# Decay rows of the delta rule turned once and spread by rounded products, units of two heads over both tiles

## Chip, cores and metric

One core of one Trainium2 chip runs the kernel in one launch. The metric is the device time of one execution in microseconds (us), median of three runs; lower is better. The engines are named as in the profile: PE (TensorE, matmuls), DVE (VectorE), ACT (ScalarE), POOL (GpSimd), and SP (SyncE, which issues nearly all DMAs).

## What is computed

Two blocks follow one another on 256 tokens of width 1024, in float32. The first mixes four branches. The second adds 16 meta tokens, runs a hybrid mixer (a Fourier branch and a gated delta rule of 8 heads, forwards and backwards) and then a mixture of 64 experts. The change concerns the delta rule. Cut to that:

```python
# q, k, v: 8 heads x 128; conv over time, silu, q and k normalized; g <= 0: log of the decay
g = jnp.cumsum(g.reshape(b, h, nc, CHUNK), axis=-1)
decay = jnp.where(lower, jnp.exp(g[..., :, None] - g[..., None, :]), 0.0)
a_mat = jnp.where(strict, einsum("bhncd,bhnsd->bhncs", k * beta[..., None], k) * decay, 0.0)
t_mat = solve_triangular(eye + a_mat, eye)              # the "inverse"
u = t_mat @ (v * beta[..., None]);  w = t_mat @ (k * beta[..., None] * exp(g)[..., None])
q_dec = q * jnp.exp(g)[..., None]
# step over the chunks: state, v_new = u - w @ state, o = q_dec @ state + (q k^T * decay) @ v_new
o = o_forward + flip(o_backward)
y_d = (rms_norm(o) * silu(z)) @ w_delta
merged = sigmoid(gate_f) * y_f + sigmoid(gate_d) * y_d;  h = h + merged @ w_out
# then the router and the experts on h
```

## The kernel before

Everything stands in one function, `build`, which writes five instruction streams by hand, one for each engine; semaphores tie them together. Nothing is reordered afterwards: what stands ahead in an engine's stream runs ahead. A projection in full precision is three rounded products for each chunk of 128 inputs (L484 to L486; the kernel splits weights and activations into a high and a low rounded part, POOL making the low part of the weights at L2925 and ACT the high part at L1443). PSUM banks are handed out by `begin(name, pool)` from small pools in turn: PJ has banks 0 to 2 (projections and z and gate products), ROWS_IN banks 3 and 4, KEYS_IN 5 and 6, WK 3 to 7 (most else). `end` marks a bank full, and the engine that has read it last marks it free; PE waits for that before it writes the bank again.

The program of PE around the change (L1114 to L1206) runs so: the keys and values are projected and turned to tokens; the **units** 0 to 3 follow between other products; the values are turned (`to_tokens`, L849, whose third bank is for the 16 meta tokens); then the four branches of the Fourier part (`wf`) and four levels for the meta tokens alternate with the first query heads; then eight query heads q0 to q7; then `z_part(0..7)` (products for z, L862), between them the norms of the queries (L826), their spread over 128 rows (`spread`, L840) and the **query units**; then two gate parts and, behind a wait for two `inverse` signals, `products_32` (L1011), which opens the combination of the block inverses, followed by the steps over the chunks. The last step adds the outputs (`o_b`).

A unit in the kernel before is four heads of one tile (128 tokens). `unit(u)` on PE makes for both directions the row of cumulated decays of each head on all 128 partitions (`row_f`, `row_b`, L978: `gl` is a full-precision column broadcast against a triangular mask) and k k^T (`kk`, L984). DVE subtracts the column and adds the mask (`unit_rows`, L2503), frees the row bank and signals `unit_u`; ACT takes the exponential (`unit_exps`, L1697); DVE multiplies by beta and k k^T (`unit_systems`, L2518). A query unit makes q k^T (L993) and, once more, the decay rows (`grow`, L1000), of which ACT takes the exponential into `qd` (`query_exps`, L1705). POOL later multiplies `qd` by the queries.

DVE also runs the query convolutions (`conv`: L2340 and four of L2344 a head), the norm factors (`factors`, L2353), the normalization (`normalize`, L2365) and the inverse of the 32 x 32 diagonal blocks: `turned` is the turned set of blocks, `pairs` the sum of it and its transpose (L2630), and `substitute(a, b)` runs the steps a to b-1 of the substitution in `inv`, two instructions each (L2539, L2541). Two transposes (L2645, L2647) end it, and DVE signals `inverse`. POOL must have cleared `inv` first (`cleared`); it does so behind `hn` (L2939), the sum of two rounded parts that the z products read. SP issues the loads in a written order; its stream stands at L3072 until `o_b` has reached four.

## Time and profile before

| | |
|---|---|
| median of three runs | 1171.86 us (1171.26 to 1172.09) |
| span of the profiled execution | 1167.6 us |
| PE busy | 1019.9 us (87%) |
| DVE busy | 506.4 us (43%) |
| POOL busy | 427.5 us (37%) |
| ACT busy | 380.4 us (33%) |
| read from memory | 302.67 MB, 260 GB/s over the span |
| chain that ended last, by engine | PE 57%, DMA 27%, DVE 8%, POOL 2%, ACT 2% |

The span is the time from the first to the last instruction of one profiled execution. The median is 4.3 us above it, which is what lies around the span. The profile's page gives the span in 40 slices: PE is busy nine tenths of each slice up to some 730 us, with little DMA at the end of that part, and from there on the DMA engines are the busy ones. The chain of waits is read backwards from the last instruction, and its shares say on which engine the time of the end passed; a share of an average over stages says nothing of one stage, so the rows below are taken from stages. In the stage table a row is a window of the span: its length, then the busy time and, in brackets, the number of instructions of PE, of PE's weight loads, of DVE, ACT and POOL, then the granted clock of TensorE as a share of full speed, the busy share of the DMA engines and what they moved. In the timelines a bracket at the end gives the idle time of the engine just before and what ended it.

### The profile page before, as it was taken

How to read it: one execution, taken by the hardware profiler on the slowest of the kernel's cores; microseconds unless marked ns; L12 is line 12 of the kernel's file. 1: busy time of each engine (PE TensorE's matmuls, PEld its weight loads, DVE VectorE, ACT ScalarE, POOL GpSimd, SP SyncE). 2: the span in 40 equal slices, each digit the busy share in tenths (PEclk: the TensorE clock that was granted, in tenths of full speed). 3: DMA queues.
4: the chain of work that ended last, by engine and by line, in shares of the span. 5: the costliest groups of instructions: out<-in, count | busy, mean ns of one | idle time of the engine just before them, and what ended most of it. 6: DMA issues, size and time to landing. Idle time of an engine off the chain costs nothing.

```text
span 1167.6 us, 20205 instructions
## 1 busy us (share of the span) xinstructions
PE 1019.9 (87%) x8173; PEld 802.9 (69%) x8173; DVE 506.4 (43%) x980; ACT 380.4 (33%) x572; POOL 427.5 (37%) x192
## 2 busy tenths in 40 slices
PE   8999999999999999999999899966767667666685
PEld 6999999999999999797989797423323232332231
DVE  4346965601136887767854543222222222222213
ACT  5554354444447656334343344100000000000002
POOL 6767868888876866143031281000000000000000
PEclk9999999999999999999999899988888888888898
DMA  7644546566656544215220889999999999999995
GB/s 248 219 129 146 178 129 187 175 192 186 183 178 196 165 146 137 59 37 217 93 80 12 326 293 383 388 425 428 429 427 428 429 427 429 428 428 429 428 420 202
DMA packets 43569, 304.75 MB, mean 261 GB/s; under 512 B 5092, under 2 KB 5476, under 8 KB 30952
## 3 DMA queue, kind: packets, MB, share of 16 engines
q1 hardware_dynamic: 43208, 303.21, 69.1%
q8 instruction: 51, 0.84, 0.3%
q10 hardware_dynamic: 288, 0.52, 0.1%
q14 instruction: 22, 0.18, 0.0%
HBM read 302.67 MB, written 1.05 MB: 260 GB/s over the span
## 4 chain that ended last, share of the span: by engine, by line
PE 57%; DMA 27%; DVE 8%; POOL 2%; issue 2%; ACT 2%; SPq 2%; DVEq 0%; ACTq 0%; POOLq 0%
DMA arena<-gate_up 24%; PE bank L484 11%; PE bank L485 11%; PE bank L486 10%; PE bank L1357 6%; PE bank L862 5%; PE bank L1378 3%; POOL rounded L2966 1%; DMA weights<-front 1%; DMA arena<-down 1%; PE bank L826 1%; DVE arena L2091 1%; POOL rounded L2925 1%; SPq L3010 1%; PE bank L1097 1%
## 5 line engine op out<-in xcount | busy, mean ns | idle before, releaser
L2925 POOL TENSOR_TENSOR rounded<-weights,rounded 128x1024 fp32r<-128x1024 f32 x152 | 370.4, 2463 | 156.3 <-ACT rounded L1443 146.9
L484 PE MATMUL bank<-rounded 128*128 128x256 f32 (+2 forms) x776 | 219.2, 282 | 2.2 <-POOL rounded L2925 2.2
L485 PE MATMUL bank<-rounded 128*128 128x256 f32 (+2 forms) x776 | 216.5, 279 | 0.0
L486 PE MATMUL bank<-rounded 128*128 128x256 f32 (+2 forms) x776 | 216.2, 279 | 0.0
L1443 ACT ACTIVATE rounded<-weights 128x1024 fp32r<-128x1024 f32 x146 | 147.4, 1052 | 80.6 <-PE bank L486 47.6
L484 PE MATMUL bank<-rounded,rounded 128*128 128x256 f32 (+3 forms) x552 | 158.3, 287 | 2.1 <-DVEq L2346 0.8
L485 PE MATMUL bank<-rounded,rounded 128*128 128x256 f32 (+3 forms) x552 | 156.2, 283 | 0.0
L486 PE MATMUL bank<-rounded,rounded 128*128 128x256 f32 (+3 forms) x552 | 156.1, 283 | 0.0
L484 PEld LDWEIGHTS bank<-rounded 128*128 128x128 f32 (+1 forms) x776 | 145.6, 188 | 4.3 <-POOL rounded L2925 2.9
L485 PEld LDWEIGHTS bank<-rounded 128*128 128x128 f32 (+1 forms) x776 | 145.5, 187 | 0.7 <-issue 0.6
L486 PEld LDWEIGHTS bank<-rounded 128*128 128x128 f32 (+1 forms) x776 | 145.2, 187 | 0.0
L1357 PE MATMUL bank<-arena 128*32 128x512 f32 x512 | 70.1, 707 | 53.5 <-DMA arena<-gate_up 53.5
L1357 PE MATMUL bank<-weights,arena 128*32 128x512 f32 x512 | 70.2, 710 | 49.9 <-DMA weights<-gate_up 48.9
L484 PEld LDWEIGHTS bank<-rounded,rounded 128*128 128x128 f32 (+1 forms) x552 | 103.2, 187 | 4.4 <-issue 1.7
L485 PEld LDWEIGHTS bank<-rounded,rounded 128*128 128x128 f32 (+1 forms) x552 | 103.3, 187 | 0.1
L486 PEld LDWEIGHTS bank<-rounded,rounded 128*128 128x128 f32 (+1 forms) x552 | 103.1, 187 | 0.1
L2833 DVE TENSOR_TENSOR arena<-arena,bank 128x256 f32<-128x256 f32 x16 | 6.7, 421 | 216.8 <-ACT arena L1902 216.8
L1357 PEld LDWEIGHTS bank<-arena 128*32 128x32 f32 x512 | 17.3, 127 | 100.9 <-DMA arena<-gate_up 53.4
L1357 PEld LDWEIGHTS bank<-weights,arena 128*32 128x32 f32 x512 | 17.9, 128 | 96.7 <-issue 96.7
L1902 ACT ACTIVATE arena<-bank 128x256 f32<-128x256 f32 x16 | 6.1, 384 | 235.7 <-PE bank L1357 235.7
L1390 PE MATMUL bank<-arena 128*128 128x512 f32 x128 | 59.3, 605 | 12.6 <-DVE arena L2838 12.6
L1321 PEld LDWEIGHTS bank<-arena 128*128 128x128 f32 x512 | 59.5, 192 | 8.3 <-issue 8.3
(465 smaller groups left out, 1456.6 us busy)
## 6 DMA issues: line engine op xcount, KB each, us to landing
weights<-front SPq DMA_DIRECT2D x165, 512.0 KB, 4.2
arena<-down SPq DMA_DIRECT2D x31, 2048.0 KB, 22.0
weights<-gate_up SPq DMA_DIRECT2D x28, 2048.0 KB, 34.7
arena<-gate_up SPq DMA_DIRECT2D x28, 2048.0 KB, 33.4
weights<-front SPq DMA_DIRECT2D x4, 2048.0 KB, 8.0
weights<-gate_up SPq DMA_DIRECT2D x8, 768.0 KB, 12.5
arena<-gate_up SPq DMA_DIRECT2D x4, 1536.0 KB, 33.7
weights<-gate_up SPq DMA_DIRECT2D x4, 512.0 KB, 7.3
```

Of the source, the lines that this page charges most:

```text
L484: nc.tensor.matmul(out, a[0], b[1], start=start, stop=False)
L485: nc.tensor.matmul(out, a[0], b[0], start=False, stop=False)
L486: return nc.tensor.matmul(out, a[1], b[0], start=False, stop=stop)
L826: last = nc.tensor.matmul(f.bank[0:SUMS, 0:n], row_of[:, SUMS - 1 - c:2 * SUMS - 1 - c], squares[:, h, 0:n], start=h == 0, stop=h == HEADS ...
L862: last = nc.tensor.matmul(f.bank[:, j * n:(j + 1) * n], w[:, c:c + P], x[:, k, :], start=k == 0, stop=k == KD - 1)
L1097: last = nc.tensor.matmul(o, new_v[l.n][:, i, :], qk[:, l.s + i, :], start=not has_state, stop=True)
L1321: last = nc.tensor.matmul(o, m_tok[:, t, k * P:(k + 1) * P], pick_m[:, t, :], start=t == 0, stop=t == TT - 1)
L1357: last = nc.tensor.matmul(banks[3][j * CAP:(j + 1) * CAP, :], xg[:, k, j * CAP:(j + 1) * CAP], gate_up[u][j][:, k * 2 * FE:(k + 1) * 2 * F ...
L1378: last = nc.tensor.matmul(banks[5 + half][j * CAP:(j + 1) * CAP, :], hid_T[:, i, j * CAP:(j + 1) * CAP], down[u][j // 2][:, c:c + 512], st ...
L1390: nc.tensor.matmul(banks[b][:, :], pick_T[:, i % 2 * P:(i % 2 + 1) * P], yb[:, i // 2 * 512:(i // 2 + 1) * 512], start=True, stop=True).th ...
L1443: nc.scalar.activation(w_hi[h % SPLIT][:, quarter(q)], raw[q % RAW], ACT.Copy).then_inc(sem("w_hi"), 1)
L2925: nc.gpsimd.tensor_tensor(lo, raw[q % RAW], hi.bitcast(f32), ALU.subtract).then_inc(sem("w_lo"), 1)
```

## The change

The cumulated decays (`gsum`) of both tiles are turned once (`turn_rows`, two transposes into one bank). DVE copies them as a high rounded part into lanes 0 to 15 of a small tile `rows_r` and as the remainder into lanes 32 to 47; a selecting matrix `pick_row_r` is set up at the start of the key convolutions. A unit is now two heads over both tiles, and each of its decay rows is one rounded product of 48 x 256 a head. Query units no longer make rows: ACT takes the exponential for `qd` from the unit's row bank, and ACT, not DVE, frees that bank. `inv` and `qd` move to the region of a later weight tile, POOL clears `inv` between its roundings, DVE's pair sum stands between the convolutions of q0 and q1, the substitution is split otherwise, and two loads of 2 MB exchange places.

```diff
@@ PE @@
+            def turn_rows():
+                f = begin("rows")
+                pe.wait_ge(sem("gl"), 3)
+                for t in range(TT):
+                    last = nc.tensor.transpose(f.bank[0:16, t * P:(t + 1) * P], gsum[:, t + 1, 0:16], ident)
+                end(f, last)
+
             def unit(u):
-                tile, half = UNITS[u]
-                at = META + (tile - 1) * P
+                pe.wait_ge(sem("gl"), 4)
                 for d, i, m in DIRS:
                     f = begin(f"row_{d}{u}", ROWS_IN)
-                    for h in range(4):
-                        j = i * HEADS + 4 * half + h
-                        last = nc.tensor.matmul(f.bank[:, h * P:(h + 1) * P], gl[:, tile, j:j + 1].to_broadcast([P, P]), omask(m),
+                    for h in range(2):
+                        j = i * HEADS + 2 * u + h
+                        last = nc.tensor.matmul(f.bank[:, h * SEQ:(h + 1) * SEQ],
+                                                pick_row_r[0:ROW_SPREAD, j:j + 1].to_broadcast([ROW_SPREAD, P]), rows_r[0:ROW_SPREAD],
                                                 start=True, stop=True)
                     end(f, last)
...
             def query_unit(u):
...
-                for d, i, m in DIRS[0:1 if tile == TT else 2]:
-                    f = begin(f"grow_{d}{u}")
-                    for h in range(4):
-                        j = i * HEADS + 4 * half + h
-                        last = nc.tensor.matmul(f.bank[:, h * P:(h + 1) * P], gl[:, tile, j:j + 1].to_broadcast([P, P]), omask(m),
-                                                start=True, stop=True)
-                    end(f, last)
@@ ACT @@
                 for d, i, m in DIRS:
                     act.wait_ge(sem("unit_u"), 2 * u + i + 1)
-                    e = qk[:, unit_lanes(i, u), :]
+                    e = pair_lanes(qk, i, u)
                     link(nc.scalar.activation(e, e, ACT.Exp))
                     act.sem_inc(sem("unit_e"), 1)
-            def query_exps(u):
...
-                    link(nc.scalar.activation(qd[:, unit_lanes(i, u), :], four_of(f.bank), ACT.Exp))
+                    f = fills[f"row_{d}{u}"]
+                    if d == "f":
+                        link(nc.scalar.activation(pair_lanes(qd, 0, u), pair_of(f.bank), ACT.Exp))
+                    else:
+                        link(nc.scalar.activation(qd[:, 16 + 2 * u:16 + 2 * u + 2, :], pair_of(f.bank)[:, 0], ACT.Exp))
                     act.sem_inc(free[f.b], 1)
                     act.sem_inc(sem("raw_qd"), 1)
@@ DVE @@
+            f = got("rows")
+            link(nc.vector.tensor_copy(rows_r[0:16], f.bank[0:16, 0:SEQ]))
+            link(nc.vector.tensor_tensor(rows_r[32:48], f.bank[0:16, 0:SEQ], rows_r[0:16].bitcast(f32), ALU.subtract))
...
                     link(last)
-                    dve.sem_inc(free[f.b], 1)
                     dve.sem_inc(sem("unit_u"), 1)
...
-            for h in range(4):
+            conv("q0", qT[:, 0, :], "q", 0, META - 2, 2)
+            link(nc.vector.tensor_tensor(pairs, turned, turned.rearrange("p c r -> p r c"), ALU.add))
+            for h in range(1, 4):
                 conv(f"q{h}", qT[:, h, :], "q", h, META - 2, 2)
...
-            link(nc.vector.tensor_tensor(pairs, turned, turned.rearrange("p c r -> p r c"), ALU.add))
             meta_x()
+            dve.wait_ge(sem("cleared"), 1)
+            substitute(0, 7)
             factors("nq", SEQ, rn2_r, 1.0, "ssn", "sdn", 2)
-            dve.wait_ge(sem("cleared"), 1)
-            substitute(0, 8)
+            substitute(7, 10)
             normalize("q", 0, qT[:, 0:4], SEQ, P ** -0.5)
-            substitute(8, 11)
+            substitute(10, 12)
@@ POOL @@
-            trail(range(WS_HALVES, N_HALVES))
-            for name in ("wf3", "q7"):
-                f = fills[name]
-                pool.wait_ge(full[f.b], f.n + 1)
-            nc.gpsimd.tensor_tensor(hn, hn_hi_r.bitcast(f32), hn_lo_r.bitcast(f32), ALU.add).then_inc(sem("hn"), 1)
+            trail(range(WS_HALVES, 2 * Q0))
             nc.gpsimd.memset(whole(inv), 0.0).then_inc(sem("pool_chain"), 1)
...
             pool.sem_inc(sem("cleared"), 1)
+            trail(range(2 * Q0, N_HALVES))
+            for name in ("wf3", "q7"):
+                f = fills[name]
+                pool.wait_ge(full[f.b], f.n + 1)
+            nc.gpsimd.tensor_tensor(hn, hn_hi_r.bitcast(f32), hn_lo_r.bitcast(f32), ALU.add).then_inc(sem("hn"), 1)
@@ SP @@
                 if ZB + i == GD:
-                    load_down_first(1, 1)
+                    load_gate_up(0, 0, [0])
...
             sp.wait_ge(sem("o_b"), 4)
             sp.dma_start(w_router, A["w_router"]).then_inc(sem("router_in"), 16)
-            load_gate_up(0, 0, [0])
+            load_down_first(1, 1)
```

How the streams now stand is seen at three places; the lines of the changed kernel are numbered anew.

On PE at unit 3, the last, and the turning of the values to tokens (L849, later L863; `bank3_free` and the like are the waits for a bank). Before:

```order
L978 MATMUL bank<-arena 128x128 [waits bank4_free]
L978 MATMUL bank<-arena 128x128 x3
L978 MATMUL bank<-arena 128x128 [waits bank3_free]
L978 MATMUL bank<-arena 128x128 x3
L984 MATMUL bank<-arena 128x128 [waits bank5_free]
L984 MATMUL bank<-arena 128x128 x3
L849 MATMUL bank<-arena 128x128 [waits bank6_free,v_done]
L849 MATMUL bank<-arena 128x128 x3
L849 MATMUL bank<-arena 128x128 [waits bank7_free]
L849 MATMUL bank<-arena 128x128 x3
L849 MATMUL bank<-arena 16x128 [waits bank3_free]
```

The same place on PE in the changed kernel (`gl` is the signal that the decay rows are there):

```order
L999 MATMUL bank<-rounded_256,rounded_16 128x256 [waits bank4_free,gl]
L999 MATMUL bank<-rounded_256,rounded_16 128x256
L999 MATMUL bank<-rounded_256,rounded_16 128x256 [waits bank3_free]
L999 MATMUL bank<-rounded_256,rounded_16 128x256
L1007 MATMUL bank<-arena 128x128 [waits bank5_free]
L1007 MATMUL bank<-arena 128x128 x3
L863 MATMUL bank<-arena 128x128 [waits bank6_free,v_done]
L863 MATMUL bank<-arena 128x128 x3
L863 MATMUL bank<-arena 128x128 [waits bank7_free]
L863 MATMUL bank<-arena 128x128 x3
L863 MATMUL bank<-arena 16x128 [waits bank3_free]
```

Eight row products have become four; the last turning group still takes bank 3, the bank of unit 3's second row.

On ACT at the same place (`unit_u`: DVE has written a row group; L1659, later L1676: the copies of the turned values). Before:

```order
L1697 ACTIVATE arena<-arena 128x512 [waits unit_u]
L1697 ACTIVATE arena<-arena 128x512 [waits act_chain,unit_u]
L1659 ACTIVATE arena<-bank 128x512 [waits act_chain,bank6_full]
L1659 ACTIVATE arena<-bank 128x512 [waits act_chain,bank7_full]
L1659 ACTIVATE arena<-bank 16x512 [waits act_chain,bank3_full]
```

The same place on ACT in the changed kernel:

```order
L1714 ACTIVATE arena<-arena 128x2x256 [waits unit_u]
L1718 ACTIVATE arena<-bank 128x2x256 [waits act_chain]
L1714 ACTIVATE arena<-arena 128x2x256 [waits act_chain,unit_u]
L1720 ACTIVATE arena<-bank 128x256 [waits act_chain]
L1676 ACTIVATE arena<-bank 128x512 [waits act_chain,bank6_full]
L1676 ACTIVATE arena<-bank 128x512 [waits act_chain,bank7_full]
L1676 ACTIVATE arena<-bank 16x512 [waits act_chain,bank3_full]
```

Behind each exponential of a row group now stands one that reads the row bank, and the bank is freed behind that.

On DVE at the query convolutions (a head is a TENSOR_SCALAR and four SCALAR_TENSOR_TENSOR). Before, at the last head and what follows (L2630 the pair sum, L2490 the meta tokens' values, L2353 the norm factors):

```order
L2340 TENSOR_SCALAR arena<-bank,arena 128x256 [waits dve_chain,bank2_full]
L2344 SCALAR_TENSOR_TENSOR arena<-bank,arena 128x256 [waits dve_chain] x2
L2344 SCALAR_TENSOR_TENSOR arena<-bank,arena 128x255 [waits dve_chain]
L2344 SCALAR_TENSOR_TENSOR arena<-bank,arena 128x254 [waits dve_chain]
L2630 TENSOR_TENSOR arena<-arena 128x1024 [waits dve_chain]
L2490 TENSOR_TENSOR arena<-bank,arena 16x512 [waits bank5_full,dve_chain]
L2490 TENSOR_TENSOR arena<-bank,arena 16x512 [waits dve_chain,bank6_full]
L2353 TENSOR_SCALAR bank<-bank 36x256 [waits dve_chain,bank7_full]
```

On DVE in the changed kernel, at the first query head and the start of the second (L2647 is the pair sum there):

```order
L2351 TENSOR_SCALAR arena<-bank,arena 128x256 [waits dve_chain,bank1_full,to_tok]
L2355 SCALAR_TENSOR_TENSOR arena<-bank,arena 128x256 [waits dve_chain] x2
L2355 SCALAR_TENSOR_TENSOR arena<-bank,arena 128x255 [waits dve_chain]
L2355 SCALAR_TENSOR_TENSOR arena<-bank,arena 128x254 [waits dve_chain]
L2647 TENSOR_TENSOR arena<-arena 128x1024 [waits dve_chain]
L2351 TENSOR_SCALAR arena<-bank,arena 128x256 [waits bank2_full,dve_chain]
```

The pair sum has moved from behind the eighth convolution to behind the first.

## Rows read from the trace of the kernel before

**Rows 1.** Stage table: window, length, busy us per engine, clock, DMA share, GB/s.

```profile
620.00:640.00 20.00, 20.00 (x152) 19.17 (x151) 8.95 (x23) 4.85 (x6) 4.68 (x2) 1.00 0.01 2
726.00:1168.00 442.00, 315.41 (x2208) 136.00 (x2208) 96.33 (x198) 37.14 (x78) 0.00 (x0) 0.87 0.97 407
```

**Rows 2.** Waits of the DMA queue: line, releaser, total us, times, longest.

```profile
SPq L3072 <- DVEq L2578: 32.0, 1, 32.0
```

**Rows 3.** PE timeline: start, us, line, operation, records; in brackets idle before.

```profile
469.51 1.03 PE L797 MATMUL bank<-arena 128*128 128x256 f32 x4
...
489.51 1.06 PE L849 MATMUL bank<-arena 128*128 128x128 f32 x8 [1.38 <-DVEq L2521]
492.06 0.61 PE L849 MATMUL bank<-arena 128*16 128x128 f32 x4 [1.49 <-DVEq L2506]
...
657.75 0.55 PE L889 MATMUL bank<-rounded,rounded 128*128 128x256 f32 x1 [4.15 <-ACT rounded L1838]
```

**Rows 4.** ACT timeline, same columns: tokens, unit, queries.

```profile
467.73 0.59 ACT L1747 ACTIVATE arena<-bank 16x512 f32<-16x512 f32 x1 [0.18 <-ACT arena L1743]
...
492.14 0.63 ACT L1697 ACTIVATE arena<-arena 128x512 f32<-128x512 f32 x1 [0.74 <-DVEq L2507]
...
526.81 0.42 ACT L1641 ACTIVATE arena<-arena 128x256 f32<-128x256 f32 x1 [2.45 <-DVEq L2347]
...
565.09 0.60 ACT L1705 ACTIVATE weights<-bank 128x512 f32<-128x512 f32 x1 [3.66 <-PE bank L1000]
```

**Rows 5.** DVE timeline, same columns: units, convolutions, norms, inverse.

```profile
201.62 1.60 DVE L2230 TENSOR_TENSOR arena<-arena 128x1024 f32<-128x1024 f32 x1 [0.24 <-DVE arena L2225]
...
479.07 1.13 DVE L2503 SCALAR_TENSOR_TENSOR arena<-bank,arena 128x128 f32<-128x128 f32 x4 [0.60 <-DVE arena L2503]
...
490.83 1.13 DVE L2503 SCALAR_TENSOR_TENSOR arena<-bank,arena 128x128 f32<-128x128 f32 x4 [0.24 <-DVE arena L2503]
...
518.38 0.48 DVE L2340 TENSOR_SCALAR arena<-bank,arena 128x256 f32<-128x256 f32 x1 [0.25 <-DVE arena L2344]
...
538.04 2.59 DVE L2630 TENSOR_TENSOR arena<-arena 128x1024 f32<-128x1024 f32 x1 [0.25 <-DVE arena L2344]
...
546.17 0.42 DVE L2353 TENSOR_SCALAR bank<-bank 36x256 f32<-36x256 f32 x1 [3.91 <-PE bank L826]
...
555.65 0.42 DVE L2365 SCALAR_TENSOR_TENSOR arena<-arena,bank 128x256 f32<-128x256 f32 x1 [0.59 <-PE bank L840]
...
558.02 0.38 DVE L2539 TENSOR_TENSOR arena<-arena 128x207 f32<-128x207 f32 x1 [0.24 <-DVE arena L2365]
...
585.41 2.07 DVE L2647 STREAM_TRANSPOSE arena<-arena 128x1024 f32<-128x1024 f32 x1
```

**Rows 6.** Chain of waits, 435 to 600: start, us, what ran.

```profile
460.29 1.98 PE bank L978 x16
462.27 0.89 PE bank L984 x8
...
523.06 4.75 POOL rounded L2925 x2
...
533.99 4.80 POOL arena L2939
538.84 3.72 PE bank L862 x16
...
555.41 0.47 PE bank L840 x4
...
564.16 1.79 PE bank L1000 x16
...
589.47 0.14 PE bank L1011
```

**Rows 7.** Stage table, same columns: after a long wait, after short ones.

```profile
658.00:664.00 6.00, 6.00 (x32) 6.00 (x32) 5.00 (x7) 3.07 (x5) 5.33 (x3) 0.55 1.01 432
492.00:494.00 2.00, 1.94 (x17) 1.88 (x18) 1.73 (x7) 1.56 (x3) 0.00 (x0) 1.00 0.70 195
```

More of the change, by code:

```diff
@@ L297, in build @@
         turned = lanes3(32)
-        inv = place(32 * 32).rearrange("p (i j) -> p i j", i=32)
+        inv_home = ARENA - BLOCK + 24 * P
+        inv = arena[:, inv_home:inv_home + 32 * 32].rearrange("p (i j) -> p i j", i=32)
         outer = place(16 * 16)
@@ L314, in build @@
         assert solve_at + 7248 <= ARENA
-        qd = ring[2].rearrange("p (s c) -> p s c", s=LH)
+        late_home = ARENA - BLOCK
+        qd = arena[:, late_home:late_home + 24 * P].rearrange("p (s c) -> p s c", s=24)
+        rows_r = rounded(RING + k_tok_at, 2 * P)
+        pick_row_r = rounded(RING + k_tok_at + 2 * P, 16)
+        ROW_SPREAD = 48
         x_meta = v_meta
@@ L981, in unit @@
                 f = begin(f"kk_{u}", KEYS_IN)
-                for h in range(4):
-                    k = kT[:, 4 * half + h, at:at + P]
-                    last = nc.tensor.matmul(f.bank[:, h * P:(h + 1) * P], k, k, start=True, stop=True)
+                for h in range(2):
+                    for t in range(TT):
+                        k = kT[:, 2 * u + h, META + t * P:META + (t + 1) * P]
+                        last = nc.tensor.matmul(f.bank[:, (2 * h + t) * P:(2 * h + t + 1) * P], k, k, start=True, stop=True)
                 end(f, last)
@@ L1175, in _ @@
             query_unit(3)
+            turn[WK] += 1
             gd_part(0)
```

56 lines of the change are left out of this document (29 added, 27 removed).

## The prediction

> **What bounds the kernel now.** I read the stage table first. From 726 us to the end the DMA engines are 0.97 busy and move 407 GB/s [rows 1]: expert weights stream in and TensorE waits for them. That stretch takes as long as its bytes, so a change of the front part shortens the run only by starting this stream earlier. It can do so one for one: at 620 to 640 the DMA share is 0.01 [rows 1], and the wait list of the DMA queue shows why: SP stands 32.0 us at L3072 [rows 2], until the last output of the delta rule is added (semaphore `o_b`). All loads behind that wait follow the delta rule. The question is therefore when the delta rule ends, and before it, when the inverses are ready, since `products_32` (589.47, [rows 6]) opens a fixed sequence of short stages that the change leaves alone. I then read the chain of waits between 460 and 590, and the timelines of PE, ACT and DVE beside it. Between the units (460 to 488) and 492 it runs on PE and then on DVE; from 492 to 514 on PE; then through the eight query convolutions of DVE to POOL's rounding (523.06) and POOL's sum `hn` (533.99), to the z products (538.84) [rows 6]. From there PE is busy without a hole to 589.47, while DVE makes the inverses beside it and ends them at 587.48, its last row being 585.41 plus 2.07 [rows 5]. So DVE has under 2 us of slack there.
>
> **What is removed from PE.** A unit's decay rows are eight full-precision products, 16 records, 1.98 us (L978 at 460.29; the next group, L984 with 0.89, follows at 462.27; [rows 6]). Now there are four rounded products of 256 columns. The nearest row is the spread of the norms, also rounded, with a broadcast column: 0.47 us for four [rows 6]. That is 1.5 us a unit, 6.0 for four. The query rows go altogether: six groups, the chain has two of them in 1.79 us [rows 6], so 5.4 us. Added are two transposes; four small ones take 0.61 [rows 3], so 0.3. PE loses 11.1 us of work. What of it reaches `products_32` is the sum below, and I find nearly nothing.
>
> **The units.** Before, DVE freed a row bank as soon as it had read it. Now ACT frees it, after the exponential of the same row for the queries. ACT's work per unit grows by one 512-wide exponential out of PSUM (0.60) and one 256-wide (0.42) [rows 4], with about 0.17 us of gap each: 1.35 us. In unit 0 these stand ahead of the Fourier copies, whose last ended at 467.73 + 0.59 = 468.32 [rows 4]; it now ends near 469.8 (the 1.35, and 0.1 to 0.2 because the two new row instructions of DVE delay ACT's last silu of v). PE's `fourier_tokens`, which needs it, started at 469.51 [rows 3] and starts near 470.0. PE's gain from units 0 and 1 is thereby gone. Unit 2 starts 0.5 late, but DVE needs only the first two products, so it begins some 0.2 earlier, and its 0.60 of waiting between the two directions [rows 5] (at 479.07) goes: DVE runs about 0.6 ahead and finishes the last row group (490.83 + 1.13 before, [rows 5]) near 491.4. PE arrives much earlier. Before, unit 3 ended at 489.51 less the 1.38 us of waiting, 488.1 [rows 3]; now it starts 0.5 late, saves 1.5 in unit 2 and 1.5 in itself, and ends near 485.6. Then PE stands. The transposes of v (L849) wait for bank 6, which DVE frees near 488.8, and the last of them for bank 3 (before, until 492.06 [rows 3]). Bank 3 now comes after DVE's 491.4 **and** two exponentials of ACT, 0.63 and 0.42 [rows 4] with gaps, near 493.0. **Term 1: 0.9 us later**, in spite of 5.4 us less work on PE. From there to the end of the meta levels PE has no wait, so the 0.9 passes to the query convolutions.
>
> **The moved pair sum.** L2630 stood behind the eight query convolutions, where DVE afterwards idled 3.91 us for the norms' product [rows 5] (at 546.17), so it cost nothing. Now it stands between the first convolution and the second (which began at 518.38, [rows 5]). Behind it on DVE stand seven convolutions; PE's fifth query head waits for the bank of the second, and ACT's silu of that head comes before the last rounding, which POOL needs 4.75 us for [rows 6] (at 523.06) and PE's seventh head waits for. Both were tight before, so the whole delay passes to the eighth head, to `hn` and to the first z product. Its price: it took 2.59, but `hn` ran on POOL until 533.99 + 4.80 = 538.8, and the remainder is 1.85; a SBUF sum of this size took 1.60 at 201.62 [rows 5]. Bounds 1.60 and 2.59; I take 1.85, because at the new place POOL is idle. The Trainium skill, "SBUF — State Buffer", section "Who interferes with whom", calls the port that VectorE and GpSimd share an exclusive lock; by it the op only ran once `hn` had ended and the price is my 1.85, while a mere sharing would leave 2.59 or less open; no single row settles that. With its 0.25 of gap: **term 2: 2.1 us later** (1.85 to 2.85).
>
> **The z products and the inverses.** z begins at 538.84 + 0.9 + 2.1 = 541.85. The earlier clearing of `inv` (two short POOL memsets in POOL's idle time) lets seven steps of the substitution fill DVE's 3.91 us of idling. But DVE then waits again: the first query normalization needs PE's spread, which stays at its place behind three z parts and the norms, and DVE started it 16.8 us after the first z product (555.65 against 538.84, [rows 5, 6]). Nothing in that stretch is shortened, so it starts at 558.65; DVE will stand about 3 us before it. From there to the end of the second transpose took 587.48 - 555.65 = 31.8 [rows 5]. Two more steps of the substitution (eight and nine: four instructions of 0.38 and a little of gap, the first at 558.02, 1.65 together, [rows 5]) now lie ahead: 30.2. The inverses are ready at 588.85, and PE starts on them at 589.0. PE gets there earlier, near 541.85 + 50.6 - 5.4 = 587.1, and waits 2 us: **the 5.4 us of query rows are worth nothing beyond making PE wait**. Against 589.47 [rows 6] the start moves some 0.4 us ahead.
>
> **Edits that I cost at nothing.** DVE's clearing and filling of the two small tiles at 386 (some 1.2 us) lies ahead of idle time and of a long stall at 399, before anything that PE waits for. The two DVE row instructions (0.9 together) push `k_done` by a microsecond to where PE just arrives; without that cover they cost under 1. POOL's query products move behind a single wait and end a long time before PE needs them. The gate and down loads exchange places on SP at equal size (2 MB), so no queue position changes for the rest. ACT loses its table loads between zz gates, where PE never waited for it.
>
> **Sum.** From 589.4 on nothing changes: the profiled execution's span goes from 1167.6 to 1167.2, and the median of 1171.86, which is 4.3 us above the span, to **1171.5**.
>
> **Rivals.** (A) *The units hand their time on.* If ACT's exponentials fit between DVE's rows, bank 3 comes with DVE's 0.6 us lead, and the pair sum costs its 1.60: z at 538.84 - 0.6 + 1.85 = 540.1, the inverses' start at 587.25, 2.2 us earlier: 1169.7. If both costs vanish, 1167.9. For it: ACT has idle time between the units. Against it: the row bank is released by the last of the four in program order. All of PE's 11.1 us (1160.8) cannot arrive, because DVE's own work between 515 and 587 fills all but some 5 us of it. (B) *Slower: TensorE's clock falls in the unit tail.* PE now stands about 3.4 us (485.6 to 489.0) and, after a microsecond of transposes, about 3.1 us more. In the trace a wait of 4.15 us at L889 [rows 3] was followed by six microseconds at a mean granted clock of 0.55, mostly the 1.2 GHz level, while waits of 1.38 and 1.49 us [rows 3] were followed by 1.00, the 2.4 GHz level [rows 7]. At 0.55 those six microseconds hold the work of 3.3, so the price is 2.7 us. The rival decides if some 3 us of standing is enough. Then all behind is 2.7 later: 1171.5 + 2.7 = 1174.2, and up to 1.0 more, 1175.2, with the dear pair sum. The Trainium skill, "TensorE: Matmul & The Clock Gate", section "HAM oscillation — how this bites in real kernels", says that PE stalls at one place of a loop drop the clock there each time; by that rule rival B holds, and the trace agrees for the long wait only. (C) *The change does not do what it says*: the rounded products run as slowly as the full ones. Then PE's stands shrink and the end is within half a microsecond of my forecast, as PE does not decide.
>
> **How the numbers follow.** Forecast 0.6, A 0.2, B 0.2; C changes no time. 0.2% is 2.3 us, about what a measurement can tell: faster means below 1169.5, slower above 1174.2. Of A somewhat over half falls below that line, of the forecast 0.1, so faster 0.2; of B half lies above, of the forecast a little, so slower 0.15; same 0.65. The range takes A to its end and B with the dear pair sum: 1167.9 to 1175.0.
>
> **What would show it.** In the new trace: L797's successor near 470.0; PE waiting for bank 3 until about 493.0, released by ACT; the pair sum near 519.3 with 1.6 to 1.9 us; PE's hole in front of its fifth and seventh query heads; the first z product near 541.9; a DVE hole of 3 us before the normalization; PE waiting about 2 us for DVE at `products_32`, near 589.0. A granted clock near 0.50 after 486 means B. If `products_32` starts near 585, term 1 or 2 was not paid; if the end doesn't move with it, the DMA stretch was read wrongly.

## The result, and the profile after

The changed kernel takes 1180.1 us (median of 8 runs, 1172.92 to 1185.12), the kernel before 1171.4 us beside it; the ratio is 1.0074 with a 95% interval of 1.0055 to 1.0092. It is slower by 0.74%, outside my range, and its runs lie 12 us apart. The profiled execution has a span of 1179.8 us in place of 1167.6. A span is one execution: it lies 1.7 us below that execution's own time (1181.48), not 4.3 as I took it before, so the changed kernel's profile shows a run 1.4 us above its median and the earlier one, by the same 1.7 us (an estimate), a run some 2 us below its own. That is why the spans lie 12.2 us apart and the medians 8.7.

The 12.2 us arise in one place, ahead of the units, and the prediction had put the edit there at nothing. At 380 us, where PE starts again after a short wait for DVE (its **restart** from here on), it still stands where it stood before, within 0.05 us. PE's timeline before and after:

```profile
380.58 0.39 PE L484 MATMUL bank<-rounded,rounded 128*128 128x272 f32 x1 [0.28 <-DVEq L2308]
```

```profile
380.54 0.39 PE L498 MATMUL bank<-rounded,rounded 128*128 128x272 f32 x1 [0.27 <-DVEq L2319]
```

Then PE of the changed kernel waits for DVE three times, 2.1 to 3.4 us, where it waited 0.3 us at most before. From the list of PE's waits, 300 to 460 us, of the changed kernel (line, releaser, us in total, times, longest):

```profile
PE bank L498 <- DVEq L2357: 3.4, 1, 3.4
PE bank L783 <- DVEq L2389: 2.8, 1, 2.8
PE bank L827 <- DVE arena L2409: 2.1, 1, 2.1
```

L783 waits for a DVE copy that stands behind the first key convolution, L827 for the decay `gl`, L498 for the fifth key convolution. So DVE is late. Its timeline in the kernel before, around the steps that make the decay (columns as in [rows 5]):

```profile
398.91 0.26 DVE L2390 TENSOR_SCALAR arena<-arena 128x16 f32<-128x16 f32 x1 [0.25 <-DVE arena L2344]
399.21 2.32 DVE L2393 SCALAR_TENSOR_TENSOR arena<-arena 16x16 f32<-16x16 f32 x1
401.56 0.16 DVE L2394 TENSOR_TENSOR arena<-arena 16x16 f32<-16x16 f32 x1
401.66 0.17 DVE L2393 SCALAR_TENSOR_TENSOR arena<-arena 128x32 f32<-128x32 f32 x1
401.86 0.19 DVE L2394 TENSOR_TENSOR arena<-arena 128x32 f32<-128x32 f32 x1
401.97 1.76 DVE L2395 RECIPROCAL bank<-bank 128x256 f32<-128x256 f32 x1
```

One of four tiny steps takes 2.32 us, the others 0.16 to 0.19. In the same stretch POOL's timeline of the kernel before, where a row is a run of rounding instructions of some 2.4 us each:

```profile
396.74 4.77 POOL L2925 TENSOR_TENSOR rounded<-weights,rounded 128x1024 fp32r<-128x1024 f32 x2 [1.83 <-ACT rounded L1443]
402.18 4.74 POOL L2925 TENSOR_TENSOR rounded<-weights,rounded 128x1024 fp32r<-128x1024 f32 x2 [0.68 <-ACT rounded L1443]
```

POOL's first pair ends at 401.51, and the long step 0.02 us behind it; in the hole until 402.18 the three others slip through. DVE in the changed kernel:

```profile
386.38 3.80 DVE L2384 CAST rounded<-arena 16x16 fp32r<-16x16 f32 x2
...
403.41 2.33 DVE L2408 SCALAR_TENSOR_TENSOR arena<-arena 16x16 f32<-16x16 f32 x1
405.77 2.32 DVE L2409 TENSOR_TENSOR arena<-arena 16x16 f32<-16x16 f32 x1
408.02 2.39 DVE L2408 SCALAR_TENSOR_TENSOR arena<-arena 128x32 f32<-128x32 f32 x1
410.45 0.19 DVE L2409 TENSOR_TENSOR arena<-arena 128x32 f32<-128x32 f32 x1
410.56 1.76 DVE L2410 RECIPROCAL bank<-bank 128x256 f32<-128x256 f32 x1
...
415.94 1.83 DVE L2419 TENSOR_TENSOR arena<-arena 16x16 f32<-16x16 f32 x1
...
418.06 2.07 DVE L2419 TENSOR_TENSOR arena<-arena 128x32 f32<-128x32 f32 x1
```

and POOL there:

```profile
380.50 14.30 POOL L2947 TENSOR_TENSOR rounded<-weights,rounded 128x1024 fp32r<-128x1024 f32 x6 [7.76 <-ACT rounded L1460]
...
400.94 9.43 POOL L2947 TENSOR_TENSOR rounded<-weights,rounded 128x1024 fp32r<-128x1024 f32 x4 [6.14 <-ACT rounded L1460]
415.36 4.72 POOL L2947 TENSOR_TENSOR rounded<-weights,rounded 128x1024 fp32r<-128x1024 f32 x2 [4.99 <-ACT rounded L1460]
```

The two new copies of 16 x 16 elements (L2384) take 3.80 us. They lie under POOL's run of six instructions. Then everything on DVE is 4.2 us late, ACT's softplus and its next rounding with it, and POOL's four instructions now stand back to back, 400.94 to 410.37. Three of the four decay steps take 2.3 to 2.4 us each, ending at 405.74, 408.09 and 410.41: one POOL instruction each. Later two remainders of the sum (L2419) take 1.83 and 2.07 under the next pair. The chain from the first step to the reciprocal takes 7.15 us in place of 2.76. Counted from PE's restart, unit 0 begins after 92.9 us in place of 79.6 (in PE's timeline at 473.41 and 460.22).

The waits are not all of these 13.2 us. Counting those for ACT too, the lists of waits have PE standing 10.2 us in this stretch, 2.0 before: 8 us more. Behind the waits the granted clock fell; before the change it was 1.00 in every window of 4 us from 380 to 476. In the changed kernel (stage table, columns as in [rows 1]):

```profile
412.00:416.00 4.00, 4.00 (x24) 4.00 (x25) 3.78 (x11) 3.75 (x5) 0.64 (x1) 0.66 0.33 120
...
428.00:432.00 4.00, 4.00 (x25) 4.00 (x25) 3.54 (x8) 2.44 (x3) 0.86 (x1) 0.71 0.01 2
...
464.00:468.00 4.00, 4.00 (x23) 4.00 (x22) 3.20 (x8) 3.42 (x7) 2.01 (x1) 0.57 0.65 165
```

One less the clock, times the window, is 1.4, 1.2 and 1.7 us in these rows, and 0.9 in two more (0.92 over 416 to 420, 0.86 over 424 to 428). So by my estimate the lower level (1.2 GHz) cost PE 5 us there: 8 us of standing and 5 of slower work make up the 13.

What follows adds up nearly as forecast. PE's timeline at unit 0, at the two waits behind unit 3, at the first z product and at `products_32`:

```profile
473.41 0.90 PE L999 MATMUL bank<-rounded,rounded 48*128 48x256 f32 x4
...
501.04 1.07 PE L863 MATMUL bank<-arena 128*128 128x128 f32 x8 [2.22 <-DVEq L2541]
504.96 1.02 PE L863 MATMUL bank<-arena 128*16 128x128 f32 x4 [2.85 <-ACTq L1721]
...
555.30 0.92 PE L876 MATMUL bank<-arena,weights 128*128 128x256 f32 x3 [0.53 <-POOL arena L2967]
...
602.20 0.21 PE L1027 MATMUL bank<-arena 32*32 32x32 f32 x1 [1.64 <-DVEq L2670]
```

From unit 0 to `products_32` it is 128.8 us, before 129.2 ([rows 6] has its end).

### The profile page after: what moved, and what is told of

It reads as the page before. It is cut to its first block, busy times and chain, and to the rows that moved or that the text cites. A ratio compares the mean times of both kernels' runs of the same rounds, so it can differ in the third digit from the quotient of the medians.

```text
span 1179.8 us, 20025 instructions
## 1 busy us (share of the span) xinstructions
PE 1020.4 (86%) x8079; PEld 801.8 (68%) x8079; DVE 517.3 (44%) x986; ACT 375.5 (32%) x570; POOL 427.4 (36%) x192
## 4 chain that ended last, share of the span: by engine, by line
PE 51%; DMA 26%; DVE 13%; issue 2%; POOL 2%; ACT 2%; SPq 2%; DVEq 0%; ACTq 0%; POOLq 0%
DMA arena<-gate_up 24%; PE bank L498 10%; PE bank L499 10%; PE bank L500 10%; PE bank L1374 6%; PE bank L876 3%; PE bank L1395 3%; DVE arena L2355 1%; POOL rounded L2987 1%; DMA weights<-front 1%; PE bank L840 1%; DVE arena L2102 1%; POOL rounded L2947 1%; DMA arena<-down 1%; SPq L3031 1%
## 5 line engine op out<-in xcount | busy, mean ns | idle before, releaser
L498 PE MATMUL bank<-rounded 128*128 128x256 f32 (+2 forms) x776 | 218.9, 282 | 2.0 <-POOL rounded L2947 2.0
L498 PE MATMUL bank<-rounded,rounded 128*128 128x256 f32 (+3 forms) x552 | 161.3, 292 | 6.9 <-DVEq L2357 5.9
L499 PE MATMUL bank<-rounded,rounded 128*128 128x256 f32 (+3 forms) x552 | 158.9, 288 | 0.0
L500 PE MATMUL bank<-rounded,rounded 128*128 128x256 f32 (+3 forms) x552 | 158.8, 288 | 0.0
L498 PEld LDWEIGHTS bank<-rounded 128*128 128x128 f32 (+1 forms) x776 | 145.5, 187 | 4.3 <-POOL rounded L2947 2.7
L498 PEld LDWEIGHTS bank<-rounded,rounded 128*128 128x128 f32 (+1 forms) x552 | 106.2, 192 | 9.1 <-DVEq L2357 3.6
L499 PEld LDWEIGHTS bank<-rounded,rounded 128*128 128x128 f32 (+1 forms) x552 | 106.2, 192 | 0.1
L500 PEld LDWEIGHTS bank<-rounded,rounded 128*128 128x128 f32 (+1 forms) x552 | 106.0, 192 | 0.1
## 6 DMA issues: line engine op xcount, KB each, us to landing
arena<-gate_up SPq DMA_DIRECT2D x28, 2048.0 KB, 33.5
```

The lines of the kernel that those rows point to most:

```text
L498: nc.tensor.matmul(out, a[0], b[1], start=start, stop=False)
L499: nc.tensor.matmul(out, a[0], b[0], start=False, stop=False)
L500: return nc.tensor.matmul(out, a[1], b[0], start=False, stop=stop)
```

## The experiments

**What makes the 13 us.** The first theory was that the copies are blocked and push the decay steps into POOL's run. Rivals were the new units and bank releases, and a loss by the delay alone. In `e1` ACT makes the copies:

```diff
-            for a in (0, 32):
-                link(nc.vector.tensor_copy(pick_row_r[a:a + 16, :], ident[a:a + 16, a:a + 16]))
...
             act.sem_inc(sem("soft"), 1)
+            for a in (0, 32):
+                link(nc.scalar.activation(pick_row_r[a:a + 16, :], ident[a:a + 16, a:a + 16], ACT.Copy))
```

> The two 16 x 16 copies that set up the selecting matrix are made by ACT instead of DVE; nothing else changes. Theory of the blocked copies (a DVE copy from SBUF to SBUF waits until POOL's running instruction ends, and the 4.2 us so lost push the decay instructions of DVE into four back-to-back POOL instructions where each waits again): the two copies' 3.8 us go, the first key convolution starts near 386.5 as before the change, the decay chain is over near 409 in place of 420, unit 0 starts near 460.5 and the run takes some 12 us less than the changed kernel, 1170 to 1173. Rival (units of two heads, row banks freed by ACT or bank waits behind 460 are the loss): at most 1 us changes, 1178 to 1182.

Measured: 1182.66 us, ratio 1.0096 (1.0082 to 1.0110). The theory's expectation missed by 10 us, and the number is the rival's. The trace says why. DVE in `e1`:

```profile
389.81 0.50 DVE L2353 TENSOR_SCALAR arena<-bank,arena 128x272 f32<-128x272 f32 x1
...
402.70 0.69 DVE L2405 TENSOR_SCALAR arena<-arena 128x16 f32<-128x16 f32 x1 [0.25 <-DVE arena L2357]
403.43 2.32 DVE L2408 SCALAR_TENSOR_TENSOR arena<-arena 16x16 f32<-16x16 f32 x1
405.78 2.32 DVE L2409 TENSOR_TENSOR arena<-arena 16x16 f32<-16x16 f32 x1
408.04 2.41 DVE L2408 SCALAR_TENSOR_TENSOR arena<-arena 128x32 f32<-128x32 f32 x1
410.48 0.19 DVE L2409 TENSOR_TENSOR arena<-arena 128x32 f32<-128x32 f32 x1
```

and POOL:

```profile
400.97 9.44 POOL L2947 TENSOR_TENSOR rounded<-weights,rounded 128x1024 fp32r<-128x1024 f32 x4 [2.68 <-ACT rounded L1460]
```

The copies' delay is gone: the convolution stands 5.86 us behind PE's restart (383.95 in this execution), before 5.43. But the two memsets (0.43) and ACT's two copies (0.46) make POOL's first pair start 0.86 us later against that restart, 17.02 in place of 16.16. The hole of 0.68 us behind it closes, since ACT's second rounding is set by PE and does not move. The decay steps again meet four instructions in a row and take 7.2 us, and unit 0 comes 90.1 us after the restart. The waits of the decay steps are the same; my claim that only the copies' delay leads into them was wrong. A delay of under a microsecond is enough.

The row ahead of the steps explains why the first of them waited in full each time. This TENSOR_SCALAR (it turns a sign) took between 0.26 and 0.70 us in eight executions and in each ended 0.02 to 0.03 us after the POOL instruction that was running (here at 403.39; POOL's first one ended at 403.37). So the first decay step starts right behind the start of POOL's next instruction, and it took 2.32 to 2.34 us in all eight. Whether the three others are caught is a matter of the hole behind the pair.

`e3` puts a delay that reads nothing where the copies stood, 14 memsets.

> As e1, with 14 memsets of 128 x 256 (0.27 us each, 3.8 us together) on DVE where the two copies stood: a delay of the same length that reads nothing. Theory of the blocked copies with the pushed decay chain: the delay itself is blameless, but the decay instructions fall into POOL's back-to-back instructions again, so unit 0 is again 10 to 14 us late and the run near 1176 to 1183. Rival (only the copies' own waiting costs, the later stalls come from elsewhere): the run is within 4 us of e1.

Measured: 1178.85 us (1175.27 to 1183.34), ratio 1.0084 (1.0063 to 1.0104). The median agrees with the theory, and the run is within 4 us of `e1`, which the rival wanted: the times do not part them, because `e1` had not lost its stalls. The trace, of the shortest run, speaks against the theory's mechanism: one decay step waited 2.32 us and the three others took 0.16 to 0.19, as before the change. Unit 0 still came 86.5 us after the restart (79.6 before, 10 to 14 us late expected): PE waited 4.4 us at L783, and the granted clock behind it was 0.66 over 395 to 399. So the delay itself was not blameless there.

`e4` adds the memsets and the two copies to the kernel before, and nothing else.

> The kernel before with nothing added but the two memsets and the two 16 x 16 copies on DVE at 386, whose result nobody reads. Theory of the blocked copies: these four instructions alone carry the loss, unit 0 is some 10 to 13 us late and the run takes 1178 to 1184 (or anything down to 1172 in runs in which POOL's instructions happen to stand otherwise). Rival (the loss comes from the rest of the change): within 1 us of the kernel before.

Measured: 1180.94 us (1171.53 to 1185.53), ratio 1.0079 (1.0053 to 1.0105). These four instructions alone carry a loss and a spread of the same size; the row products, units, banks and moved work of the change are not needed for it. In the profiled execution (1176.31, below the median) unit 0 came 86.7 us after the restart, 7 us late where 10 to 13 were expected, and only one decay step waited; the long runs were not profiled.

**Taking the waits away.** In `e5` each decay step reads at most one operand from SBUF. ACT writes its last softplus step to the PSUM bank of the projection, DVE's intermediate goes there too, and the remainder reads the sum from PSUM. The TENSOR_SCALAR ahead goes, its sign is taken in the second step, and the two copies are on ACT as in `e1` (diff cut):

```diff
-                last = nc.scalar.activation(gx[p, t], gx[p, t], ACT.Ln, bias=1.0)
+                last = nc.scalar.activation(in_ab(96)[p, t], gx[p, t], ACT.Ln, bias=1.0)
...
-            link(nc.vector.tensor_scalar(nea, nea, -1.0, None, ALU.mult))
...
-                link(nc.vector.scalar_tensor_tensor(gl[p, t], gl[p, t], 0.0, gx[p, t], ALU.max, ALU.add))
-                nc.vector.tensor_tensor(gl[p, t], gl[p, t], nea[p].unsqueeze(1).to_broadcast(shape), ALU.mult).then_inc(sem("gl"), 1)
+                link(nc.vector.scalar_tensor_tensor(in_ab(144)[p, t], gl[p, t], 0.0, in_ab(96)[p, t], ALU.max, ALU.add))
+                nc.vector.scalar_tensor_tensor(gl[p, t], in_ab(144)[p, t], -1.0, nea[p].unsqueeze(1).to_broadcast(shape),
+                                               ALU.mult, ALU.mult).then_inc(sem("gl"), 1)
...
-                link(nc.vector.tensor_tensor(krem[p, t], gsum[p, t, 16:32], gsum[p, t, 0:16], ALU.subtract))
+                link(nc.vector.tensor_tensor(krem[p, t], sums_p[:, :, 16:32], gsum[p, t, 0:16], ALU.subtract))
```

> As e1, and DVE's six decay steps are written so that each reads at most one operand from SBUF (ACT's last softplus step and the intermediate go to the PSUM bank of the projection; the sum's remainder is taken from PSUM). Theory (in e1 a shift of half a microsecond closed the hole between two POOL pairs, so that the decay steps, which read two operands from SBUF, waited for four POOL instructions one after the other; the same steps carry most of the loss in the changed kernel): with one SBUF operand they wait for none, the chain from the first step to the reciprocal takes under 1.5 us in place of 7 to 9, unit 0 starts 79.5 to 81 us after the first rest of the third final group (90.1 in e1, 79.6 before the change), and the run is at the kernel before within 1.5 us: 1169 to 1172, 11 us less than e1. Rival (the loss sits in the new row products, ACT's release of the row banks or other parts of the change): within 3 us of e1, 1179 to 1184.

Measured: 1169.98 us, ratio 0.9990 (0.9980 to 1.0001), 12.7 us less than `e1`. DVE in `e5`:

```profile
401.62 0.17 DVE L2409 SCALAR_TENSOR_TENSOR bank<-arena,bank 16x16 f32<-16x16 f32 x1 [0.25 <-DVE arena L2358]
401.82 0.16 DVE L2410 SCALAR_TENSOR_TENSOR arena<-bank,arena 16x16 f32<-16x16 f32 x1
401.91 0.17 DVE L2409 SCALAR_TENSOR_TENSOR bank<-arena,bank 128x32 f32<-128x32 f32 x1
402.12 0.19 DVE L2410 SCALAR_TENSOR_TENSOR arena<-bank,arena 128x32 f32<-128x32 f32 x1
402.25 1.77 DVE L2413 RECIPROCAL bank<-bank 128x256 f32<-128x256 f32 x1
```

POOL in `e5`, as back to back as in `e1`:

```profile
399.84 9.45 POOL L2951 TENSOR_TENSOR rounded<-weights,rounded 128x1024 fp32r<-128x1024 f32 x4 [2.56 <-ACT rounded L1460]
```

Under the same run of four POOL instructions the same steps take 0.63 us in place of 7.2. That is the cleanest pair of the study. The Trainium skill, "SBUF — State Buffer", section "Who interferes with whom", says that a VectorE instruction with two SBUF inputs, and a copy or cast in a two-port mode, contend with a GpSimd instruction that reads SBUF, that the loser stands still until the other is done, and that an instruction with one SBUF input does not contend outside those modes. The traces agree: beside a running POOL instruction 2.3 us with two SBUF inputs, 0.16 to 0.19 with one.

`e9` parts the two pieces: the decay steps as in `e5`, the copies on DVE as in the change.

> The changed kernel with the decay steps written as in e5 (one SBUF operand each) and with the two 16 x 16 copies left on DVE as the change has them. It parts the two pieces of the loss: the copies' own waiting (3.8 us in the changed kernel's trace) and what the decay steps lose behind them. Theory: the copies still take about 3.8 us and delay the gate projection's sums and with them ACT's next rounding, so that PE stands some 2.8 us at L783 as in the changed kernel, while the decay steps take under 1.5 us; unit 0 comes 2 to 4 us later than in e5 and the run takes 2 to 4 us more than e5, 1172 to 1174, of the changed kernel's 8.7 us the smaller part. Rival (the copies are the whole loss, the decay steps only follow): as the changed kernel, 1177 or more. Second rival (the copies are hidden once the decay steps don't wait): as e5 within 1 us.

Measured: 1174.49 us, ratio 1.0034 (1.0018 to 1.0050). That is half a microsecond above the theory's range and clear of both rivals. Against the changed kernel (1.0074) the rewritten decay steps are worth 0.40%; against `e5` (0.9990) the copies' own waiting with what follows it costs 0.44%, some 5 us each. These are not fixed shares of the loss: with the copies on ACT the same rewriting was worth 1.06% (`e1` at 1.0096 against `e5`). In the profiled execution unit 0 came 82.6 us after the restart, 81.2 in `e5`: 1.4 us where 2 to 4 were expected, of the 4.5 us between the medians. A second execution of it:

> The kernel of e9 once more, for a second profiled execution: in the first one unit 0 came only 1.4 us later than in e5, while the medians lie 4.5 us apart. Theory (the copies' waits are paid in full in some executions: PE's wait of 2.8 us at L783 and what follows from it on ACT and POOL): a run of 1176 or more shows unit 0 at 84 us or more behind the restart of the final group, a run of 1172 to 1174 shows 82 to 83 again. Rival (the rest of the 4.5 us has nothing to do with this stretch): 82 to 83 us whatever the time.

Measured: 1175.28 us, unit 0 after 85.6. There the granted clock was 0.73 in the four microseconds behind PE's wait of 2.8 us at L783, and 1.00 behind the same wait in `e9`. So the copies cost 1.4 to 4.4 us by that stretch; the longest runs of this kernel (up to 1179.7) were not seen in a profile and stay open.

**Why the runs lie 12 us apart.** Two more executions of the changed kernel.

> The changed kernel once more, for a second profiled execution beside the first (its eight timed runs lay between 1172.9 and 1185.1). Theory (what the run loses is set by how DVE's decay steps fall into POOL's running instructions): the stretch from the third rest of the final groups (380.5 in the first profile) to unit 0, 92.9 us there and 79.6 before the change, differs between executions by whole POOL instructions of 2.4 us, and the run's time follows it; a short run shows fewer decay steps of 2 us and more. Rival (the spread comes from the DMA stream behind 726 or from the start): the stretch is again 92 to 94 us, whatever the time.

> As e10, a third profiled execution of the changed kernel: same expectations.

Measured: 1171.92 and 1183.06 us; unit 0 after 84.1 and 92.9 us. So 8.9 of the 11.1 us between them lie in this stretch, as the theory has it; 2.6 lie ahead of the restart (378.43 against 381.06), and what follows unit 0 takes 0.3 back. POOL in `e10`:

```profile
398.85 4.77 POOL L2947 TENSOR_TENSOR rounded<-weights,rounded 128x1024 fp32r<-128x1024 f32 x2 [6.15 <-ACT rounded L1460]
404.32 4.74 POOL L2947 TENSOR_TENSOR rounded<-weights,rounded 128x1024 fp32r<-128x1024 f32 x2 [0.70 <-ACT rounded L1460]
```

and in `e11`:

```profile
401.47 9.44 POOL L2947 TENSOR_TENSOR rounded<-weights,rounded 128x1024 fp32r<-128x1024 f32 x4 [6.15 <-ACT rounded L1460]
```

With the hole of 0.70 us at 403.62 one decay step waits in `e10` (2.32 us) and the others pass in 0.16 to 0.19; without it three wait in `e11`, and two remainders behind them. PE seems to open the hole. The stage tables just behind PE's wait at L783 (2.8 us in both; columns as in [rows 1]), `e10`:

```profile
392.00:396.00 4.00, 4.00 (x22) 4.00 (x22) 3.33 (x11) 0.76 (x5) 0.70 (x1) 0.62 0.69 232
```

and `e11`:

```profile
394.60:398.60 4.00, 4.00 (x33) 4.00 (x34) 3.33 (x11) 0.74 (x5) 0.72 (x1) 1.00 0.73 232
```

In `e10` the clock fell to the lower level behind the wait (0.62 over four microseconds), ACT got the gate's products 1.3 us later against the restart, its rounding that follows them came 1.3 us later too, and POOL's second pair left a hole. Of the six executions with this wait of 2.8 us (after, `e4`, `e9` to `e12`) the clock fell behind it in three. Four of the six have the decay steps with two SBUF operands: where the clock stayed (after, `e11`), unit 0 came after 92.9 us in both; where it fell (`e10`, `e4`), the hole was open and unit 0 came after 84.1 and 86.7. In `e9` and `e12`, where no decay step can be caught, the lower clock only cost time (82.6 and 85.6). No run sets the clock, so this cause is argued from the traces and not shown by an experiment. Nor is it the whole spread: the restart alone lies between 378.4 and 384.0 us in the profiles of all these kernels, and the 23 runs of the kernel before beside `e5` lie 8 us apart.

**My two terms, and a better version.** `e2` is `e1` with the pair sum back behind the convolutions.

> As e1, and the pair sum goes back behind the eighth query convolution. If my term for the moved pair sum holds (2.07 us plus its gap in the changed kernel's trace), the first z product comes 2.0 us earlier than in e1, and the end too, since DVE still has holes of 1.85 and 3.1 us before the normalization to take it in: 2 us less than e1. Rival (the substitution then starts late and gives the time back at products_32): equal to e1 within 0.5 us.

Measured: 1175.97 us, ratio 1.0049 (1.0034 to 1.0063). That is 6.7 us less than `e1`, where 2 were expected; from unit 0 to the first z product it is 79.7 us in place of 82.6, so 2.9 of it. Of the rest, in the two profiles, 2.3 us lie ahead of the restart and 1.6 behind the start of `products_32`; from the restart to unit 0 both take the same (90.3 and 90.1). Neither place holds an edit of `e2`, and why they differ stays open. In `e6`, on top of `e5`, the turned values go to free banks, and ACT copies them ahead of unit 3's exponentials:

```diff
-            to_tokens("v", 1, lambda h: v_T[1][:, h, :], 2, ((6,), (7,), (3,)))
+            to_tokens("v", 1, lambda h: v_T[1][:, h, :], 2, ((7,), (0,), (1,)))
...
+            tokens("v", 1)
             unit_exps(3)
-            tokens("v", 1)
```

> As e5, and the three turnings of the values behind unit 3 go to banks 7, 0 and 1, which nobody holds, in place of 6, 7 and 3; ACT copies them ahead of unit 3's exponentials. In the changed kernel PE stood 2.2 and 2.9 us there and then ran 1.5 us slower at a granted clock of 0.50. Theory (PE alone sets the path from there to the first query convolution): the two waits and the slow stretch go, the first Fourier product group starts some 5 us earlier against unit 3 than in e5, and the run is 4 to 6 us shorter than e5. Rival (DVE's units and transposes or the rounding of the weights are due there anyway): 0 to 1.5 us.

Measured: 1163.13 us, ratio 0.9945 (0.9930 to 0.9959), 6.9 us less than `e5`. PE's waits of 2.2 and 2.7 us behind unit 3 are gone, and so is the slow clock after them. The stage table, 494 to 500 us, of `e5` and then of `e6`:

```profile
494.00:500.00 6.00, 4.28 (x23) 4.05 (x24) 4.30 (x10) 4.67 (x8) 0.00 (x0) 0.55 0.33 102
```

```profile
494.00:500.00 6.00, 5.94 (x85) 5.54 (x85) 5.08 (x7) 2.56 (x5) 4.15 (x2) 1.00 0.10 16
```

The same stage stands some 4.6 us earlier in `e6`; there, over 489 to 495, the clock is 1.00 as well. From unit 0 to the first z product `e6` takes 76.8 us, `e5` 81.8. From there to `products_32` it is 46.9 against 48.6; in `e5` the clock fell at the start of that stretch, too (0.65 over 546 to 550), in `e6` not. `e7` adds the pair sum's old place:

> As e6, and the pair sum goes back behind the eighth query convolution. If its term holds, 2.0 to 2.7 us less than e6 (e2 against e1 at the first z product: 2.65). Rival (it delays the substitution and products_32 waits longer for DVE): within 0.7 us of e6.

Measured: 1163.26 us, ratio 0.9934 (0.9922 to 0.9947). In the traces 2.1 us less pass between unit 0 and `products_32` (121.6 against 123.7 us), as expected; the two ratios differ by 0.0011 with intervals that overlap, so the measured time leaves it open. Both versions are faster than the kernel before by 0.55 to 0.66%.

`e8` is the control: the decay steps of `e5` in the kernel before.

> The kernel before with the decay steps written as in e5 and nothing else. There one of these steps waited 2.3 us for POOL in the trace, while PE had no wait until 441. Theory (PE is the bound there, DVE has slack): within 1 us of the kernel before. Rival (DVE's stalls before the units are on the path of the kernel before too): 2 us less.

Measured: 1171.77 us, ratio 1.0006 (0.9995 to 1.0017). Nothing gained there, as expected: unit 0 comes 79.6 us after the restart in both, so DVE's stall was hidden before the change, and the shift by the new instructions took its cover away.

## Why the prediction was wrong, step by step

- **The step that failed** is the part "Edits that I cost at nothing": DVE's setting up of the two small tiles at 386, "some 1.2 us", "ahead of idle time and of a long stall at 399, before anything that PE waits for". Its size was 4.2 us, since each of the two copies stood until a POOL instruction ended. Its cover was not there: PE waits 2.8 us at L783 for a copy behind the first key convolution. And the "long stall at 399", which I took for slack, was the same kind of wait, the first of four steps that can be caught, so a shift of DVE or POOL multiplied it. In its place the runs showed 13.2 us ahead of unit 0: some 8 us more of waiting on PE, and 5 us at the lower clock behind those waits, which no part of the prediction looked for there. I had seen a 16 x 16 instruction of 2.32 us in the trace and had not asked what it waited for, though I applied the very rule to the pair sum.
- **Term 1** (0.9 us at the units): from unit 0 to the last turning of the values 31.6 us, before 31.8 [rows 3, 6]; in `e10` 32.5. So -0.3 to +0.7, less than forecast, and no more than executions differ by (33.5 in `e8`, where nothing of the units has changed). The place and the releaser were right: PE waited 2.22 us for DVE's bank 6 and 2.85 for ACT's release of bank 3.
- **Rival B** (the clock) came beside it, though PE stood only 2.2 and 2.9 us where the rival had 3.4 and 3.1. Windows inside the second of these waits and behind it in the changed kernel:

```profile
502.00:504.00 2.00, 0.11 (x1) 0.00 (x0) 1.63 (x7) 1.50 (x3) 0.92 (x1) 0.50 0.71 244
506.00:508.00 2.00, 2.00 (x11) 2.00 (x11) 1.89 (x1) 1.64 (x3) 0.00 (x0) 0.50 0.10 39
```

  At 0.50, the 1.2 GHz level, the first Fourier group took 4.5 us in place of 3.1: +1.4, where I had 2.7. `e6` shows that waits and clock together were worth 5 us of path.
- **Term 2** (2.1 us): the pair sum took 2.07 us at its new place with POOL idle, where I took 1.85; the DVE rows of the changed kernel, with the hole of 3 us that I forecast in front of the first normalization, and one of 1.85 in front of the norm factors, which I had taken as filled:

```profile
533.01 2.07 DVE L2647 TENSOR_TENSOR arena<-arena 128x1024 f32<-128x1024 f32 x1 [0.25 <-DVE arena L2355]
...
562.71 0.42 DVE L2364 TENSOR_SCALAR bank<-bank 36x256 f32<-36x256 f32 x1 [1.85 <-PE bank L840]
...
572.11 0.42 DVE L2376 SCALAR_TENSOR_TENSOR arena<-arena,bank 128x256 f32<-128x256 f32 x1 [3.14 <-PE bank L854]
```

- **The z products and the inverses** held closely in this execution: from the first z product to `products_32` 46.9 us, forecast 47.15, before 50.6 (48.6 in `e11`, where the granted clock was 0.59 over 556 to 560); PE waited 1.64 us for DVE there, forecast 2. The 5.4 us of query rows only made PE wait, as said.
- **The unit's rows** were mis-sized a little: four rounded products take 0.66 to 0.68 us (units 1 to 3), not 0.47; 1.3 saved a unit, not 1.5.
- **The end** followed the start of the stream one for one: `products_32` 12.7 us later (589.47 to 602.20), the span 12.2.

From unit 0 on the sum came out at -0.4 us, as forecast, but to the tenth that is luck: term 1 was 1.2 us smaller than forecast, and the clock, which the sum had at nothing, took 1.4 us. Other executions of the changed kernel took 130.7 (`e10`) and 131.1 us (`e11`) from unit 0 to `products_32`, where this one took 128.8; the kernel before took 129.2, `e8` 130.8. `e5`, in which DVE's decay steps wait for nobody and ACT makes the copies, lies at 0.9990 of the kernel before, forecast 0.9997: the rest of the change is worth nearly nothing, as I said. What failed is the edit at 386, with its 13 us ahead of unit 0.

## What to carry to other kernels

Before you put a small DVE instruction into a stretch where POOL works, look at which operands it reads: a copy or a scalar step from SBUF to SBUF, or two operands in SBUF, may cost up to a whole POOL instruction each, here 2.4 us for 256 elements. An operand in PSUM avoids it (`e5`). ACT's copies took 0.46 us, but POOL stood idle then; in the kernel before, ACT's SBUF-to-SBUF instruction L1641 took 0.43 us beside a running POOL instruction (at 414.88) and without one (417.83). An unexplained long row of a tiny instruction in the trace is not slack but a warning, and a chain of such rows can turn a shift of 0.9 us into ten (`e1`). What PE's waits cost is not only the waits: here 5 us of lower clock came behind 8 of standing. When two product groups in a row need banks that slower engines hold, give the later one banks that are free: with the lower clock that followed the waits, that was worth 6.9 us here.

## What the runs showed of the hardware that I had not expected

- Of a chain of blocked DVE instructions each waits anew: between two of POOL's back-to-back instructions just one gets through (403.41, 405.77, 408.02 in the changed kernel, 2.3 to 2.4 us each). A blocked one also sets DVE in step with POOL: the copies and decay steps above ended 0.02 to 0.05 us after a POOL instruction, and the next one met the whole of the instruction that followed.
- The same wait of PE, 2.8 us, was followed by the lower clock in three of six executions and by the full one in the others (0.62 and 1.00 in the windows above).
- A lower clock can go with a shorter run: behind it ACT and POOL's second pair came 1.3 us later and DVE got through, unit 0 after 84.1 against 92.9 us (`e10`, `e11`). That the clock is the cause is argued from the traces.
